# A decoder trunk rebuilt as one pass with features on partitions, folded attention weights and column-tiled convolution

**Trace summary.** The page is one execution under the profiler, slowest core; times in us unless marked ns, Lnnn a source line. Parts: engine busy times, 40 slices in busy tenths (PEclk is TensorE's granted clock), DMA queues, the critical chain, the costliest instruction groups (busy, mean ns, idle before and its releaser), DMA issues.

```text
span 1177.9 us, 18213 instructions; the slowest of 8 cores (1164.5 to 1177.9 us)
## 1 busy us (share of the span) xinstructions
PE 1023.5 (87%) x5904; PEld 528.4 (45%) x5904; DVE 565.2 (48%) x1083; ACT 436.7 (37%) x816; POOL 68.8 (6%) x92
## 2 busy tenths in 40 slices
PE   1695998867998999999995399997998999999994
PEld 1344774424443443434442246873444444444442
DVE  4555336520454646455544577436255154254347
ACT  5322267433663222223114732358176201101115
POOL 1000000000300111110000000001000000000000
PEclk9997999977999999989998589999999999999998
DMA  9603406822698597968483602104925033722503
GB/s 235 112 1 56 87 1 96 120 49 42 134 163 117 75 153 110 159 103 127 68 120 92 196 1 46 29 9 71 162 39 83 1 45 64 107 36 46 81 1 145
DMA packets 62095, 99.63 MB, mean 85 GB/s; under 512 B 2760, under 2 KB 33608, under 8 KB 61973
## 3 DMA queue, kind: packets, MB, share of 16 engines
q0 software_dynamic: 54608, 74.65, 43.4%
q1 hardware_dynamic: 7397, 23.82, 6.6%
HBM read 162.40 MB, written 12.12 MB: 148 GB/s over the span
## 4 chain that ended last, share of the span: by engine, by line
PE 74%; DVE 7%; DMA 7%; ACT 6%; issue 5%; DVEq 0%; POOL 0%; ACTq 0%; SPq 0%; POOLq 0%
PE ps L382 72%; DMA arena<-w_in 4%; DMA y<-arena 2%; DVE arena L1121 2%; PE ps L391 1%; ACT arena L647 1%; ACT L831 1%; DVE arena L871 1%; ACT arena L659 1%; DVE arena L1100 1%; ACT arena L831 1%; DVE arena L1142 1%; DVE arena L982 1%; DVE arena L916 1%; PE ps L628 0%
## 5 line engine op out<-in xcount | busy, mean ns | idle before, releaser
L382 PE MATMUL ps<-arena 128*128 128x512 bf16 (+2 forms) x5304 | 966.6, 341 | 40.2 <-ACT arena L683 8.4
L382 PEld LDWEIGHTS ps<-arena 128*128 128x128 bf16 x5304 | 481.0, 99 | 510.0 <-issue 100.4
L871 DVE TENSOR_TENSOR arena<-arena,ps 128x512 f32<-128x512 f32 (+1 forms) x272 | 178.7, 683 | 60.2 <-PE ps L382 57.9
L1100 DVE TENSOR_TENSOR arena<-ps,arena 128x512 bf16<-128x512 f32 (+1 forms) x110 | 63.0, 586 | 230.5 <-PE ps L382 168.1
L831 ACT ACTIVATE arena<-ps 128x512 f32<-128x512 f32 (+1 forms) x110 | 55.0, 514 | 252.1 <-PE ps L382 251.9
L391 PE MATMUL ps<-arena 128*128 128x128 bf16 (+4 forms) x472 | 48.8, 260 | 99.6 <-ACT arena L659 84.9
L671 ACT ACTIVATE arena<-ps 128x512 f32<-128x512 f32 (+8 forms) x154 | 71.5, 507 | 143.7 <-PE ps L382 121.4
L647 ACT ACTIVATE arena<-arena 128x1024 bf16<-128x1024 f32 (+1 forms) x70 | 73.6, 1051 | 53.1 <-DVE arena L871 48.8
L391 PEld LDWEIGHTS ps<-arena 128*128 128x128 bf16 (+4 forms) x472 | 37.9, 117 | 115.8 <-issue 110.2
L862 DVE TENSOR_TENSOR arena<-ps,arena 128x1024 bf16<-128x1024 bf16 (+1 forms) x53 | 60.7, 1164 | 44.4 <-PE ps L391 44.4
L1142 DVE SCALAR_TENSOR_TENSOR arena<-arena,ps 128x256 f32<-128x256 bf16 x128 | 53.8, 421 | 20.7 <-DMA arena<-ck 6.0
(11 more groups left out here) (67 smaller groups left out, 324.0 us busy)
## 6 DMA issues: line engine op xcount, KB each, us to landing
arena<-x SPq DMA_DIRECT2D x16, 512.0 KB, 6.0
arena<-ck POOLq DMA_DIRECT2D x16, 512.0 KB, 16.4
arena<-cv POOLq DMA_DIRECT2D x16, 512.0 KB, 18.7
arena<-w_gate POOLq DMA_DIRECT2D x8, 1024.0 KB, 13.0
arena<-w_up POOLq DMA_DIRECT2D x8, 1024.0 KB, 20.6
arena<-w_down POOLq DMA_DIRECT2D x8, 1024.0 KB, 25.6
y<-arena SPq DMA_DIRECT2D x16, 512.0 KB, 2.8
arena<-w_in POOLq DMA_DIRECT2D x6, 1024.0 KB, 25.2
```

What stands on the lines that cost most here:

```text
L382: ins = e.matmul(out=out, lhsT=l, rhs=r, start=(n == 0), stop=(n == len(pairs) - 1))
L871: e.tensor_tensor(out=xs, in0=xs, in1=psf(k)[0:urows(u), :], op=ALU.add).then_inc(*dv.up(("free",) + k, ("x",) + k))
L1100: e.tensor_tensor(out=intv[:, j, c0:c0 + w], in0=psf(k)[:, 0:w], in1=fsgv[:, n % 2, 0:w], op=ALU.mult).then_inc(*dv.up(("free",) + k, ("fi ...
```

**Old kernel.**

| what | value |
| --- | --- |
| median of 3 runs | 1176.75 us (1175.07 to 1177.31) |
| the profiled execution: its own time, its span | 1179.45 us, 1177.9 us |
| TensorE matmul busy | 1023.5 us (87%), 5904 matmuls |
| TensorE weight load busy (overlaps) | 528.4 us |
| VectorE busy | 565.2 us (48%) |
| ScalarE busy | 436.7 us (37%) |
| GpSimd busy | 68.8 us (6%) |
| mean granted TensorE clock, cores 0 to 7 | 0.942 to 0.948 |
| HBM read, written | 162.40 MB, 12.12 MB |
| chain that ended last | PE 74%, DVE 7%, DMA 7%, ACT 6%, issue 5% |

**Computes.**

```
def layer(x, pool_hist, conv_hist, start_pos, mk, mv, g_mix, w_in, pool_map_w, pool_map_b, pool_scale,
          conv_dw_w, conv_dw_b, conv_ln_g, conv_ln_b, w_out, g_attn, w_q, w_o, g_ffn, w_gate, w_up, w_down):
    h = rmsnorm(x, g_mix)
    u = h @ w_in
    a = u[..., :POOL_WIDTH]
    val = u[..., POOL_WIDTH:POOL_WIDTH + CONV_CH]
    gate = u[..., POOL_WIDTH + CONV_CH:]
    glu = val * jax.nn.sigmoid(gate)
    a_ext = jnp.concatenate([pool_hist, a], axis=1)
    g_ext = jnp.concatenate([conv_hist, glu], axis=1)
    ya = pool_mixer(a_ext, start_pos, pool_map_w, pool_map_b, pool_scale)
    yb = conv_mixer(g_ext, conv_dw_w, conv_dw_b, conv_ln_g, conv_ln_b)
    x = x + jnp.concatenate([ya, yb], axis=-1) @ w_out
    x = x + cross_attn(rmsnorm(x, g_attn), mk, mv, w_q, w_o)
    h = rmsnorm(x, g_ffn)
    x = x + (jax.nn.silu(h @ w_gate) * (h @ w_up)) @ w_down
    return x, a_ext[:, -POOL_HIST:], g_ext[:, -CONV_HIST:]

def cross_attn(h, k, v, w_q, w_o):
    B, L, _ = h.shape
    q = (h @ w_q).reshape(B, L, MEM_HEADS, MEM_HEAD_DIM)
    s = jnp.einsum('blhd,bmhd->bhlm', q, k).astype(jnp.float32) / math.sqrt(MEM_HEAD_DIM)
    p = jax.nn.softmax(s, axis=-1).astype(v.dtype)
    o = jnp.einsum('bhlm,bmhd->blhd', p, v).reshape(B, L, D_MODEL)
    return o @ w_o
```

**Change tried.** The whole program is rebuilt. x, the residual and all activations have features on partitions, prepared so on the host together with the weights; sums over features are matmuls with a matrix of constants, after a tree of additions on VectorE. The mixer goes through 5 tiles of up to 416 tokens, all of them before attention. Keys are multiplied by w_q and values by w_o once, so that scores are the normalised x times the folded keys, and the folded values give the residual's increment; the softmax has tokens on partitions and subtracts its maximum. The residual is stored to HBM after attention and loaded again in 5 tiles of 414 for the FFN, whose weights stay in SBUF once loaded. The convolution's matmuls hold 32 channels x 4 taps on partitions and write 32 output rows each, at the four column positions of the array; DMAs make the shifted copies. The sample group's cached keys and values are worked on TensorE between the FFN's matmuls of tiles 0 to 3.

```diff
--- before.py
+++ after.py
...
-BLOCKS = ((0, 4), (4, 4), (8, 4), (12, 4), (16, 3), (19, 3))
-NBK = len(BLOCKS)
-NR = 4
...
+TOK = (0, 384, 800, 1216, 1632)
+NPR = (384, 416, 416, 416, 416)
+NCOL = (400, 416, 416, 416, 416)
+NT = 5
...
+FTOK = (0, 414, 828, 1242, 1656)
+FPR = (414, 414, 414, 414, 392)
+FCOL = (414, 414, 414, 414, 408)
...
+def mixer_steps():
+    yield "sq", 0
+    yield "n1sum", 0
+    yield "rstd", 0, (("n1", 0),)
+    for k in range(8):
+        yield "h", 0, k
+    for t in range(NT):
+        for c in range(4):
+            yield "gv", t, c
+            if t == 0 and c == 1:
+                yield "sq", 1
+            if c == 0 and t > 0:
+                yield "pool", t - 1, 2
...
+        if t == 2:
+            for i in range(4):
+                yield "kv", 1, i
...
+            yield "pm", t - 1
+            for j in range(8):
+                yield "wo", t - 1, j
+                if t < 4:
+                    yield "h", t + 1, j
+                if j == 4 and t + 2 < NT and t != 2:
+                    yield "sq", t + 2
+            if t == 1:
+                yield "n2s",
+        if t == 0:
+            yield "samp",
+        yield "conv", t
+        if t == 0:
+            yield "memsq",
+            yield "sq", 2
...
+        yield "pool", t, 1
+        if t == 1:
...
+def attn_steps():
+    for u in range(18):
+        if u < 16:
+            yield "sc", u
+        yield "pn", u - 1
+        if 0 <= u - 2:
+            yield "tr", u - 2
+        tt, i = divmod(u, 4)
+        if i == 0 and tt < 3:
+            yield "n2sq", tt + 1
+        if i == 1 and tt < 3:
+            yield "n2sum", tt + 1
+            yield "rstd", 20 + tt, (("n2", tt + 1),)
+        if i == 2 and u >= 6:
+            for j in range(8):
+                yield "pv", tt - 1, j
+        if i in (1, 2) and tt < 3:
+            for k in range(4):
+                yield "h2", tt + 1, 4 * (i - 1) + k
+        if u == 12:
+            yield "n3sq", 0
+        if u == 13:
+            yield "n3sum", 0
...
+def ffn_steps():
+    tokens = sample_tokens()
+    for f in range(5):
...
+            yield "dn", f, d
+            if f < 4 and d == 0:
+                yield "n3sum", f + 1
+                yield "rstd", 40 + f, (("n3", f + 1),)
+                for k in range(8):
...
+                elif what == "conv":
+                    t = st[1]
+                    n = NPR[t]
+                    if t == 0:
+                        e.wait_ge(*dv.at(("cw", 3)))
+                    for c in range(4):
+                        e.wait_ge(*d_sh[c].at((t, 3)))
+                        b = bank(("cv", t, c))
+                        for q in range(8):
+                            for r in range(4):
+                                ins = e.matmul(out=b[32 * r:32 * r + 32, 0:n], lhsT=cw[:, c, r, q, :],
+                                               rhs=S[:, c, r, 4 * q:4 * q + n], start=(q == 0), stop=(q == 7),
+                                               tile_position=(0, 32 * r))
+                        ins.then_inc(*mm.up(("cv", t, c)))
...
+                elif what == "fk":
+                    hd = st[1]
+                    r = 8 + hd
+                    v = rpiece(r, "p (c f) -> p c f", c=2)
+                    e.wait_ge(*d_ring[r % 4].at(r))
+                    e.wait_ge(*ac.at(("KT", 3)))
+                    for f2 in range(4):
+                        b = bank(("fk", hd, f2))
+                        for ff in range(2):
+                            f = 2 * f2 + ff
+                            for dc in range(2):
+                                ins = e.matmul(out=b[:, 256 * ff:256 * ff + 256], lhsT=v[:, dc, f * 128:f * 128 + 128],
+                                               rhs=KT[:, 2 * hd + dc, :], start=(dc == 0), stop=(dc == 1))
...
+                elif what == "fv":
+                    hd = st[1]
+                    r = 12 + hd
+                    v = rpiece(r, "p (c n) -> p c n", c=2)
+                    e.wait_ge(*d_ring[r % 4].at(r))
+                    e.wait_ge(*ac.at(("VT", 3)))
+                    for mc in range(2):
+                        for hf in range(2):
+                            group(("fv", hd, mc, hf), lambda b: b,
...
+                elif what == "sc":
+                    u = st[1]
+                    tt, i = divmod(u, 4)
+                    if i == 0:
+                        e.wait_ge(*dv.at(("h2", tt, 7)))
+                    if u == 0:
+                        e.wait_ge(*ac.at(("Kp", 3, 2)))
+                        e.wait_ge(*dv.at(("Kp", 3, 3)))
+                    for hh in range(2):
+                        group(("sc", u, hh), lambda b: b,
+                              [(h2[tt % 2][:, k, 128 * i:128 * i + 128], Kp[:, k, 512 * hh:512 * hh + 512]) for k in range(8)])
...
+                elif what == "tr":
+                    u = st[1]
+                    e.wait_ge(*dv.at(("Pb", u)))
+                    b = bank(("tr", u)).bitcast(BF16)
+                    for m in range(8):
+                        ins = e.transpose(out=b[:, 128 * m:128 * m + 128], in_=Pb[u % 2][:, 128 * m:128 * m + 128], identity=idb)
+                    ins.then_inc(*mm.up(("tr", u)))
...
+                elif what == "pv":
...
+                            e.wait_ge(*dv.at(("Vp", 3, 1, 1)))
+                    group(("pv", tt, j), lambda b: b, [(Vp[:, m, 128 * j:128 * j + 128], PT[tt % 2][:, m, :]) for m in range(8)])
...
+                elif what == "gu":
+                    _, f, j = st
...
+                    if f == 0:
+                        e.wait_ge(*d_gu[j].at(0))
+                    for w in range(2):
+                        group(("gu", f, j, w), lambda b: b[:, 0:n], [(gu[j][:, w, k, :], h3[:, k, 0:n]) for k in range(8)])
...
+                elif what == "dn":
...
+                    if f == 0 and d == 0:
+                        e.wait_ge(*d_dn[0].at(0))
+                        e.wait_ge(*d_dn[1].at(0))
+                    b = bank(("dn", f, d))
+                    for j in range(NJ):
+                        if d == 0 and j in (0, NJ - 2, NJ - 1):
+                            e.wait_ge(*dv.at(("int", f, max(j, NJ - 3))))
+                        ins = e.matmul(out=b[:, 0:n], lhsT=dn[:, j, 128 * d:128 * d + 128], rhs=inter[:, j, 0:n],
+                                       start=(j == 0), stop=(j == NJ - 1))
+                    ins.then_inc(*mm.up(("dn", f, d)))
...
+                elif what == "s_k":
+                    bb = st[1]
+                    r = s_slot[("k", bb)]
...
+                    for dc in range(2):
+                        for hd in range(4):
+                            ins = e.matmul(out=ps_t[32 * hd:32 * hd + NS, 7, 0:256], lhsT=Qz[:, 2 * hd + dc, NS * bb:NS * bb + NS],
+                                           rhs=v[:, 2 * hd + dc, :], start=(bb == 0 and dc == 0), stop=(bb == NS - 1 and dc == 1),
+                                           tile_position=(0, 32 * hd), skip_group_check=True)
+                    ins.then_inc(*mm.up(("s_k", bb)))
...
+                elif what == "sc":
+                    u = st[1]
+                    use(EXP)
+                    s = sst[u % 3]
+                    for hd in range(4):
+                        key = ("sc", u, hd // 2)
+                        e.wait_ge(*dv.at(("nb", u)))
+                        if u >= 2:
+                            e.wait_ge(*dv.at(("Pb", u - 2)))
+                        done = [("ex", u, hd)] + ([("free",) + key] if hd % 2 == 1 else [])
+                        e.activation(out=P[u % 2][:, 256 * hd:256 * hd + 256], in_=psf(key)[:, hd % 2 * 256:hd % 2 * 256 + 256],
+                                     func=AF.Exp, scale=0.0625, bias=s[:, 4 + hd:5 + hd],
+                                     accum_out=s[:, 8 + hd:9 + hd]).then_inc(*ac.up(*done))
...
+                elif what == "sc":
+                    u = st[1]
+                    s = sst[u % 3]
+                    if u >= 3:
+                        e.wait_ge(*dv.at(("Pb", u - 3)))
+                    if u == 0:
+                        e.wait_ge(*mm.at(("wo", 4, 7)))
+                    for hh in range(2):
+                        e.wait_ge(*mm.at(("sc", u, hh)))
+                        e.tensor_reduce(out=s[:, 2 * hh:2 * hh + 2], in_=psf(("sc", u, hh)).rearrange("p (h m) -> p h m", h=2),
+                                        axis=AX.X, op=ALU.max).then_inc(*dv.up(("mx", u, hh)))
+                    e.wait_ge(*dv.at(("mx", u, 1)))
+                    e.tensor_scalar(out=s[:, 4:8], in0=s[:, 0:4], scalar1=-0.0625, scalar2=None, op0=ALU.mult).then_inc(*dv.up(("nb", u)))
...
+                elif what == "pn":
+                    u = st[1]
...
+                    e.wait_ge(*ac.at(("ex", u, 3)))
+                    e.reciprocal(out=s[:, 12:16], in_=s[:, 8:12]).then_inc(*dv.up(("rc", u)))
+                    e.wait_ge(*dv.at(("rc", u)))
+                    if u >= 2:
```

(140 more changed lines are left out.)

1975 lines of the change are left out of this document (935 added, 1040 removed).

**After the run.** Run time went down by 7.1%.

| what | before | after |
| --- | --- | --- |
| median of 3 runs | 1176.75 us | 1092.72 us (1091.28 to 1096.31) |
| ratio, 95% interval | | 0.9295 (0.9257 to 0.9333) |
| span of the profiled core | 1177.9 us | 1091.1 us |
| TensorE busy | 1023.5 us | 870.4 us |
| TensorE not busy (span less busy) | 154.4 us | 220.7 us |

The kernel is 84 us faster. TensorE's busy time fell by 153.1 us, its time without a matmul grew by 66.3 us, and the difference is the 86.8 us of the two spans.

What follows compares the result with a forecast made beforehand. The prediction took TensorE to bound the kernel, busy 1023.5 of 1177.9 us. Its matmul terms summed to 850 to 860 us busy; with 115 us idle the likeliest time was 970 us, range 910 to 1045.

Steps and rivals of the forecast that it cites:

- the matmul sum: TensorE's matmuls in the whole new kernel, added up from prices per matmul: 850 to 860 us busy.
- side by side at 29 us: Convolution's 640 matmuls of 128x32: in fours 29 us, taken at 0.85; full width in turn 118 us.
- The mixer's 870 matmuls: Projections, map, LayerNorm and first norm sums: 870 matmuls of 416 columns at about 184 ns, 160 us.
- The matmuls of 512 with keys, values and folding: Attention's 256 score and 256 value matmuls 115 us; keys, values and folding about 40 us with remaining sums.
- The samples: The sample group's work on TensorE, expected to add about 10 us.
- The FFN's 2660: FFN with its sums: 2,660 matmuls of 414 columns, 490 us.
- I expect 115 us idle: TensorE's idle time over the new kernel, with new waits, attention's ramp and the samples' two-slot ring: 115 us.
- Start and tail, "stay": Idle time at the kernel's start and tail was expected to stay as in the kernel before.
- ScalarE stands in tile 0 for the third x tile, about 20 us: New wait in mixer tile 0: ScalarE held up until the third x tile is there, about 20 us.
- "10 to 15 us" for w_down after attention: Weights landing after attention in some 73 us, against 65 us of matmuls before the first down: 10 to 15 us wait.
- The two buffers that the samples' caches pass through in turn: The samples' two-slot ring, counted without its own figure within the 115 us of expected idle time.
- The rival of slower than before: Near 1185 us, if column tiles ran in turn with weight loads open and vector work delayed mixer tiles; chance 0.03.

Runs made afterwards that it cites:

- both edits to the start: Kernel after, with w_out and first w_k loads held until tile 0's shifted copies landed, and x tile 2 loaded early: 1074.6 us, ratio 0.9137.

**Why the prediction was wrong.**

The prediction said 970 us, 910 to 1045, from 856 us of TensorE work and 115 us without. The time was 1092.7 us. The direction held and the matmul sum nearly so; the term for TensorE's idle time was about half of what it is.

**The main cause of the gain: the convolution on four column positions.** A convolution matmul here holds 128 rows and writes 32 output rows, so that four fit beside each other in the array. The prediction took side by side at 29 us with 0.85 and in turn at 118 us. Measured, the group costs 29.9 us. With all 640 matmuls on one column position, so that three quarters of the output rows are left out and 20 filler matmuls (7.0 us) write them, it costs 116.9 us and the kernel 1166.1 us (ratio to the kernel before 0.9902, against 0.9295). So the positions side by side carry some 64 to 71 of the 84 us gained. In the trace the alternating matmuls start in fours, 2 to 5 ns apart, and those on one position each 175 to 179 ns after the one before. The Trainium skill, "TensorEngine Tiling (Array Packing)", Key Properties, says that different tiles can run their matmuls in parallel; by that rule, the runs agree, 45 ns against 181 ns a matmul. The Trainium skill, "TensorE: Matmul & The Clock Gate", Part 3, has a measured 2.38 times for three column tiles of 512 columns; here four tiles of 416 gave 181/45 = 4.0 times over a long alternating stream.

**The rest of the matmul work: most of it saved, and paid away as waits.** By groups of matmuls, the convolution fell by 84 us, transposes by 38 us (48.8 to 10.8 us with the samples' four), the samples' narrow matmuls by 55 us (72.5 to 17.3 us: caches, projections and their own tile), and the full-width ones rose by 26 us. That is 151 us less, 153 us by TensorE's busy time, against the 168 us that 856 us of busy time implies. The groups after add up to 887 us and overlap by 17 us where they meet, so the prediction's sum, which was made of the prices of groups, was 31 us low. The mixer's 870 matmuls, priced at 184 ns, took 177 us instead of 160 (200 ns for those of 416 columns). The matmuls of 512 with keys, values and folding took 162 instead of 155 us: 552 at 250 instead of 225 ns. The samples took 17 instead of 10 us. The FFN's 2660 took 490 us, as forecast. The granted clock was 0.89 in attention and 0.67 to 0.73 between 60 and 147 us, where TensorE worked for a third of the time; over the whole kernel before it was 0.944. Folding the query and output weights saved little: the kernels' lists have 672 matmuls of 512 columns in attention before and 512 after, 36 us at 225 ns, and the folding takes 64 matmuls of 256 columns (8.4 us) and 32 of 512.

**The failed step: "I expect 115 us idle".** It is 220.7 us, and this is where the forecast gain went. The prediction read the 154 us of the kernel before as waiting at the start, at turns between stages and in the tail. More than half of them are the waits of the transposes for ScalarE's normalised tiles, 29.3 us in the first 60 us and 55.6 us later:

```profile
PE ps L391 <- ACT arena L659: 84.9, 26, 16.6
```

It gave the norms of the new kernel no term. Term by term:

- Start and tail, "stay": 38.3 us without a matmul in the first 60 us, where before it was 33.7 us, and 13.5 us at the end. Right.
- "ScalarE stands in tile 0 for the third x tile, about 20 us": TensorE waits 28.3 us, and ScalarE stands 12.3 us of it for x. The wait is real, but the load is only part of it: with the load placed ahead of the state stores 15.7 us are left.
- Missed: the first convolution waits 21.6 us for its shifted copies. The DMA engines are full or nearly so until then (187 GB/s and share 1.04 from 30 to 60 us, 180 GB/s and 0.83 up to 81 us, then 0.20) with x, memory, states, and 4.2 MB of w_out and w_k that are not yet needed. With those held back until the copies have landed the wait is gone, but the wait for the third x tile grows to 46.8 us, and the kernel gains 5 to 8 us (1087.7 us). With that tile's load placed early as well it takes 1074.6 us, and four cores of eight go on at 90 to 93 us; with the weights held until the tile has landed all eight go on at 91 to 96 us, instead of 117 to 123, but the kernel takes 1072.2 us. So the two waits are one chain through the DMA, and behind it stand ScalarE's wait for the samples' vector work (13.9 us) and the wait for w_down.
- Missed: the norm sums. Sixteen times besides the first sum of the kernel and the one behind the third x tile the matmul list comes to a sum whose squares ScalarE and VectorE have not finished: 60.6 us in pieces of up to 8.2 us, 4.4 us of it in the first 60 us, three of 5.7 to 5.8 us in attention alone. The idle time of the norms has moved and not gone. That sums placed later would save it was not tried.
- Missed: short waits for other results of ScalarE and VectorE, 47 us after the first 60: five of up to 3.5 us (15.3 us) for the pooling map's output, one of 8.3 us for a copy of the folded keys, and smaller ones. The prediction's terms with a figure come to about 82 us, which left some 33 us for attention's ramp, the samples' buffers and all else.
- "10 to 15 us" for w_down after attention: 15.3 us in the slowest core, 8.0 to 14.7 us in the others, landing after 59.9 us where 73 us were forecast for all the weights behind attention. Right.
- The two buffers that the samples' caches pass through in turn: 2.2 us of waits. Small, as hoped.

The rival of slower than before, column tiles in turn with their weight loads in the open and vector work holding TensorE back by some 70 us, came true at most in its second half: the four positions worked side by side, while TensorE's idle time grew by 66 us, from waits for VectorE, ScalarE and the DMA. With one column position the kernel was at 1166.1 us, close to the 1176.75 us of before: the other changes together are worth 1%, or 1.5% without the filler.

**What to carry to other kernels.**

Column tiles pay in full when neighbours in the stream differ in position: alternated matmul by matmul four ran at a time (45 ns), in runs of eight two at a time (97 ns). When a rewrite removes matmul work, price TensorE's waits one by one along its in-order list, every norm sum among them; here 66 of 153 us came back as waits. In the first 100 us order the loads by when they are needed, prefetched weights last, and judge a wait's removal by when TensorE next works without one, in every core and not only the slowest, since the next wait in the chain may take it all.

**What the runs showed of the hardware.**

- The same narrow matmul of 416 columns has a mean of 339 or 340 ns of its own in every order, but takes 45, 97 or 181 ns of TensorE's time with four positions alternating, four in runs of eight, and one. A single one's duration in a trace tells nothing of this; the count over the busy time does, and so do the starts: in fours 2 to 5 ns apart, in pairs 5 to 18 ns apart, and single, 175 to 179 ns apart.
- From the tiled convolution to full-width matmuls the timeline shows no gap: 128 narrow ones begin at 160.53 us and last 5.81 us, and the full-width matmuls that follow begin at 166.27 us.
- The mean granted clock of the kernel with less TensorE work is lower (0.915 against 0.944).
- Cores of one execution differ. With both edits to the start the second piece of the third x tile, the same bytes in each core, took 18.8 to 25.2 us to land in four cores and 32.3 to 41.9 us in the other four, and the first four ended at 1042.0 to 1049.2 us, the others at 1063.2 to 1069.0 us.
